# A two-layer attention block: x's rows split first and squared in the layer's head, the first weight unit in halves, the values' unit rounded ahead of the spread's copy

## The chip, the cores and the metric

The kernel runs on one core of a Trainium2 chip. Times are device microseconds of one execution, from the profile and from timed runs; the time before is the median of three runs.

## The reference

x has 512 tokens of 1024 columns, in float32. There are two layers, and each is:

```python
xn = rms_norm(x, attn_norm[l])
(nsa_q, kv_c, kv_s, kv_w, nsa_g, cq, ckv, k_rope_raw, gate_a, gate_b) = split_cols(xn @ w_in[l])
o_a = nsa_attention(...)      # compressed, selected and window branch, 8 heads of 64, keys and queries roped
o_b = mla_attention(...)      # low-rank queries and keys, 8 heads
merged = sigmoid(gate_a) * (o_a @ nsa_w_o[l]) + sigmoid(gate_b) * (o_b @ mla_w_o[l])
x = x + merged @ w_out[l]
hn = rms_norm(x, mlp_norm[l])
x = x + square(relu(hn @ w_up[l])) @ w_down[l]
```

The result is `rms_norm(x, final_norm)`. `rms_norm` divides each token by the root of its mean square and multiplies by a gain per column.

## The kernel before

x lies transposed: eight rows of tiles x[:, m, :] (128 columns by 512 tokens). A product of float32 is made of three products of rounded parts: each operand is split into a rounded part (hi, ACT's copy) and a rest (lo, what is missing, VectorE or POOL), and `three` (L1374 to L1377) adds hi*hi, hi*lo and lo*hi. x is scaled by the norm's gain and split into xg; its root mean square per token is not applied to xg but to the products, with rs, a tile that holds 1/root for every token in all partitions.

Weights come in units of 128x1024 floats (512 KB). SP loads them into two slots (`stage`), ACT rounds one into `wsplit` (`split_hi`, L599), VectorE, for some POOL, writes the rest (`split_lo`, L927, L492), and a tile of eight rows, so 24 products, uses it up (`tile`, `project`). A slot is loaded anew when its unit is split, a split begins when the unit two before it is used up. Small units have slots of their own (`stage_n`). The order of the units at the head of a layer is written out in PREFIX: KC, VC (keys and values of the compressed branch), KS, V0 (first half of the values), KW, V1, Q0 and so on; each engine goes through PREFIX in a loop of its own, and semaphores alone tie the engines together.

The start: ACT's queue loads x in four transfers of two rows, SP's the first unit, then the second once x's third transfer has landed, then two small units once the last has. POOL's queue loads the parameters (par_all) first and, once x's second transfer has landed, three constants (constf, cmasks, rope). ACT splits unit 0, then, for each row of x, squares it into F (L605) and rounds it into xg (L606); VectorE adds the square to the sum in F[:, 2] (L938) and writes the row's rest (L931). KC's tile takes each row as its rest is there. Then VectorE waits for all three constants and casts the masks (L957). At the end of a layer the same row loop (`square`, `norm_sum`) follows each row's last addition into x, for the next layer's norm.

The head of a layer, in order: ACT and VectorE split VC's unit. TensorE does KC's tile, then four products of the sum of squares with ones (`mean_square`, L1395, eight instructions), so that the mean square lies in SB[1]. ACT takes the root (`root`, L610), VectorE the reciprocal and a diagonal tile (`norm_diagonals`), TensorE spreads it over all partitions (`spread`, L1400) before VC's sixth row, and ACT copies it into rs (L614). VectorE multiplies rope's tables by rs (L1211), then KC's tile by a table (`cosines`, L977); ACT copies KC's tile with its halves exchanged (`swap`, L635); VectorE rotates and adds (L981, L989); ACT copies the tokens of the compressed blocks (`copies`, L670), VectorE adds the position codes (`blocks`, L1009), and the same goes on for KS, VC and KW, with the units' splits between these steps in the order of PREFIX. ACT rounds V0's unit between the swap of KC and the copies; POOL writes its rest (L492).

After the last layer TensorE turns x (L1772), 22 of the transposes stand ahead of `mean_square(L * 2)`, and ACT and VectorE scale the turned tiles by 1/root and send them out.

Of the kernel before, what the change touches and what calls it, by code (L numbers as in the profile page):

```python
# [12 lines left out]
P = 128  # L13
L = 2
# [142 lines left out]
ROPED = [("KC", 0), ("KS", 0), ("KW", 0), ("Q", 0), ("Q", 1), ("Q", 2), ("Q", 3)]  # L157

# [43 lines left out]
def build(nc, units, units_n, params, x_in, tables, cf32, cmasks, gates_dram, out):  # L202
    ctx = ExitStack()
    with ctx:
# [159 lines left out]
        s_x = sems("s_x0", "s_x1", "s_x2", "s_x3")  # L364
# [56 lines left out]
        def _(sp):  # L421
# [7 lines left out]
            for slot in range(2):  # L429
                if slot == 1:  # L430
                    sp.wait_ge(s_x[2], 16)
                sp.dma_start(stage[:, slot, :], units[slot]).then_inc(s_w[slot], 16)
            sp.wait_ge(s_x[3], 16)
# [29 lines left out]
        def _(pool):  # L463
            pool.dma_start(par_all[:, :], params).then_inc(s_params, 16)
# [131 lines left out]
        def _(act):  # L596
# [4 lines left out]
            def square(n, m, x_ready, gain):  # L601
                act.wait_ge(s_gfree, x_ready)
                if m >= 3:
                    act.wait_ge(s_sqadd, n * KT + (m - 1))
                act.activation(F[:, m % 2 if m > 0 else 2, :], x[:, m, :], ACT.Square).then_inc(s_sq, 1)  # L605
                act.activation(xg[:, 0, m, :], x[:, m, :], ACT.Copy, scale=gain).then_inc(s_xhi, 1)  # L606
# [9 lines left out]
            for i in range(4):  # L616
                act.dma_start(x[:, 2 * i:2 * i + 2, :], x_in[:, 2 * i:2 * i + 2, :]).then_inc(s_x[i], 16)
            act.wait_ge(s_eps, 1)
            act.activation(nmx[:, 0:1], eps, ACT.Sqrt)
            split_hi(0, 0)  # L620
            act.wait_ge(s_params, 16)
            for m in range(KT):
                act.wait_ge(s_x[m // 2], 16)
                square(0, m, GFREE0 - KT + (m + 1), par_all[:, PR_ATTN + m:PR_ATTN + m + 1])
            with act.Fori(0, L) as l:
# [169 lines left out]
                split_hi(l, 1)  # L795
                act.wait_ge(s_par, l + 1)
                act.wait_ge(s_init, 2)
                root(l * 2)
                for u, item in enumerate(PREFIX):
                    name, i = item  # L800
                    if u in BN and item != ("GATE", FIRST_GATE - 1):
                        split_hi(l, BIG[BN[u] + 2])
                    if u == 0:
                        spread(l * 2)
                    if name == "VC":
                        copies(0)
# [25 lines left out]
                    if item in ROPED:  # L832
                        swap(ROPED.index(item))
# [58 lines left out]
                for m in range(KT):  # L892
                    split_hi(l, U_OUT + m + 2)
                    square(l * 2 + 1, m, l * NG + (G_OUT + m + 1 + GFREE0), par[:, PR_MLP + m:PR_MLP + m + 1])
# [16 lines left out]
                for m in range(KT):  # L911
                    if m < KT - 1:
                        split_hi(l, NU - KT + m + 2)
                    square(l * 2 + 2, m, (l + 1) * NG + (GFREE0 - KT + m + 1), nextgain[:, m:m + 1])
# [7 lines left out]
        def _(dve):  # L922
# [10 lines left out]
            def norm_sum(n, m, gain):  # L933
                dve.wait_ge(s_sq, n * KT + (m + 1))
                if m > 0:
                    if m > 1:
                        dve.wait_ge(s_sqadd, n * KT + m)
                    dve.tensor_tensor(F[:, 2, :], F[:, 2, :], F[:, m % 2, :], ALU.add).then_inc(s_sqadd, 2 if m == 1 else 1)  # L938
                dve.wait_ge(s_xhi, n * KT + (m + 1))
                rest(xg[:, 1, m, :], x[:, m, :], gain, xg[:, 0, m, :]).then_inc(s_xlo, 1)  # L940

# [11 lines left out]
            split_lo(0, 0)  # L953
            for m in range(KT):
                norm_sum(0, m, par_all[:, PR_ATTN + m:PR_ATTN + m + 1])
            dve.wait_ge(s_const, 48)
            dve.tensor_copy(constb[:, :, :].rearrange("p c n -> p (c n)"), F[:, 4, 0:3 * P]).then_inc(s_masks, 1)  # L957
            with dve.Fori(0, L) as l:
# [239 lines left out]
                split_lo(l, 1)  # L1198
                dve.wait_ge(s_xlo, l * 16 + 8)
# [128 lines left out]
                for m in range(KT):  # L1328
# [4 lines left out]
                    norm_sum(l * 2 + 1, m, par[:, PR_MLP + m:PR_MLP + m + 1])  # L1333
# [39 lines left out]
        def _(pe):  # L1373
# [18 lines left out]
            def mean_square(n):  # L1392
                pe.wait_ge(s_sqadd, n * KT + KT)
# [9 lines left out]
            with pe.Fori(0, L) as l:  # L1403
# [156 lines left out]

                for item in PREFIX:
# [178 lines left out]
                def up(f):  # L1740
                    for m in range(KT):
# [9 lines left out]
                        if isinstance(f, int) and m == 0:  # L1751
                            mean_square(l * 2 + 1)
# [22 lines left out]

            pe.wait_ge(s_gfree, L * NG + (GFREE0 - KT + 7))
# [4 lines left out]
            mean_square(L * 2)  # L1781
# [122 lines left out]
```

## Time and profile before

| | |
|---|---|
| three runs, us | 1549.37, 1550.97, 1550.94; median 1550.94 |
| profiled execution, us | 1549.4; its span 1547.5, mean granted clock 0.997 |
| busy share of the span | TensorE 97%, VectorE 58%, ACT 47%, POOL 28% |
| chain that ended last | TensorE 80%, issue 9%, VectorE 3%, POOL 3%, ACT 2%, DMA 1% |
| HBM | 143.78 MB read, 10.49 MB written |

PE is TensorE, PEld its weight loads, DVE VectorE, ACT ScalarE, POOL GpSimd, SP the engine that issues most transfers; L605 is line 605 of the kernel. A product of 128x512 is shown with 0.39 us but follows the one before after 0.23, as products are pipelined. A busy TensorE is therefore not proof of full use, and a wait of another engine costs nothing by itself.

### The profile page before, as it was taken

How to read it: one execution, taken by the hardware profiler on the slowest of the kernel's cores; microseconds unless marked ns; L12 is line 12 of the kernel's file. 1: busy time of each engine (PE TensorE's matmuls, PEld its weight loads, DVE VectorE, ACT ScalarE, POOL GpSimd, SP SyncE). 2: the span in 40 equal slices, each digit the busy share in tenths (PEclk: the TensorE clock that was granted, in tenths of full speed). 3: DMA queues.
4: the chain of work that ended last, by engine and by line, in shares of the span. 5: the costliest groups of instructions: out<-in, count | busy, mean ns of one | idle time of the engine just before them, and what ended most of it. 6: DMA issues, size and time to landing. Idle time of an engine off the chain costs nothing.

```text
span 1547.5 us, 23290 instructions
## 1 busy us (share of the span) xinstructions
PE 1508.3 (97%) x7404; PEld 1260.6 (81%) x7404; DVE 890.0 (58%) x1537; ACT 723.9 (47%) x1316; POOL 437.4 (28%) x456
## 2 busy tenths in 40 slices
PE   6999999999999999999999999999999999999997
PEld 5888888888888888888888788787878888888886
DVE  6765755766654444535556757566675535354455
ACT  6753777874432222222366547777744212222233
POOL 1301666775010100101021036767730201010011
PEclk9999999999999999999999999999999999999999
DMA  5333212125222222322324422111352222223223
GB/s 194 109 130 123 91 67 76 42 89 173 100 95 96 95 95 95 96 95 99 105 69 136 150 82 83 56 69 57 96 176 96 96 95 96 101 94 104 95 95 109
DMA packets 43273, 155.56 MB, mean 101 GB/s; under 512 B 5312, under 2 KB 5312, under 8 KB 43168
## 3 DMA queue, kind: packets, MB, share of 16 engines
q1 hardware_dynamic: 36864, 133.19, 25.6%
q0 software_dynamic: 5728, 19.00, 3.6%
q10 hardware_dynamic: 576, 2.10, 0.4%
q8 instruction: 51, 0.84, 0.2%
q14 instruction: 54, 0.44, 0.1%
HBM read 143.78 MB, written 10.49 MB: 100 GB/s over the span
## 4 chain that ended last, share of the span: by engine, by line
PE 80%; issue 9%; DVE 3%; POOL 3%; ACT 2%; DMA 1%; POOLq 0%; DVEq 0%; ACTq 0%
PE G L1375 13%; PE G L1377 13%; PE G L1376 13%; PE O L1377 8%; PE O L1376 8%; PE O L1375 8%; PE O L1648 3%; PE T L1624 3%; PE S L1599 2%; PE T L1375 1%; PE T L1376 1%; PE T L1377 1%; POOL wsplit L492 1%; PE O L1450 1%; DVE F L1326 1%
## 5 line engine op out<-in xcount | busy, mean ns | idle before, releaser
L599 ACT ACTIVATE wsplit<-stage 128x1024 fp32r<-128x1024 f32 x229 | 242.4, 1058 | 608.9 <-PE G L1377 280.4
L927 DVE TENSOR_TENSOR wsplit<-stage,wsplit 128x1024 fp32r<-128x1024 f32 x181 | 264.3, 1460 | 70.7 <-ACT wsplit L599 64.1
L1375 PE MATMUL G<-xg,wsplit 128*128 128x512 f32 x592 | 238.6, 403 | 12.4 <-DVE xg L931 10.8
L585 POOL TENSOR_TENSOR F<-Y 128x512 f32<-128x512 f32 x64 | 68.4, 1069 | 637.3 <-DVE Y L1343 637.3
L1377 PE MATMUL G<-xg,wsplit 128*128 128x512 f32 x592 | 231.6, 391 | 0.0
L1376 PE MATMUL G<-xg,wsplit 128*128 128x512 f32 x592 | 231.6, 391 | 0.0
L492 POOL TENSOR_TENSOR wsplit<-stage,wsplit 128x1024 fp32r<-128x1024 f32 x48 | 116.1, 2419 | 138.3 <-ACT wsplit L599 137.8
L1134 DVE CUSTOM_DVE_ANT_0 F<-S,F 128x512 f32<-128x512 f32 x192 | 93.7, 488 | 101.6 <-PE S L1599 64.4
L1375 PEld LDWEIGHTS G<-xg,wsplit 128*128 128x128 f32 x592 | 111.6, 189 | 37.2 <-DVE xg L931 13.8
L754 ACT ACTIVATE F<-F,nmx 128x512 f32<-128x512 f32 x192 | 107.7, 561 | 64.9 <-DVE nmx L1134 63.1
L1377 PEld LDWEIGHTS G<-xg,wsplit 128*128 128x128 f32 x592 | 111.4, 188 | 24.4
L1376 PEld LDWEIGHTS G<-xg,wsplit 128*128 128x128 f32 x592 | 111.7, 189 | 20.7 <-issue 1.0
L1375 PE MATMUL G<-area,wsplit 128*128 128x512 f32 x320 | 124.7, 390 | 0.1
L1375 PE MATMUL O<-area,wsplit 128*128 128x512 f32 x320 | 124.5, 389 | 0.0
L1376 PE MATMUL G<-area,wsplit 128*128 128x512 f32 x320 | 124.5, 389 | 0.0
L1377 PE MATMUL O<-area,wsplit 128*128 128x512 f32 x320 | 124.5, 389 | 0.0
L1377 PE MATMUL G<-area,wsplit 128*128 128x512 f32 x320 | 124.5, 389 | 0.0
L1376 PE MATMUL O<-area,wsplit 128*128 128x512 f32 x320 | 124.5, 389 | 0.0
L1144 DVE TENSOR_TENSOR area_b<-T,area_b 128x512 fp32r<-128x512 f32 x192 | 92.8, 483 | 25.1 <-ACT area_b L749 22.3
L1375 PE MATMUL O<-xg,wsplit 128*128 128x512 f32 x256 | 99.6, 389 | 0.0
L1376 PE MATMUL O<-xg,wsplit 128*128 128x512 f32 x256 | 99.6, 389 | 0.0
L1377 PE MATMUL O<-xg,wsplit 128*128 128x512 f32 x256 | 99.6, 389 | 0.0
(286 smaller groups left out, 3001.9 us busy)
## 6 DMA issues: line engine op xcount, KB each, us to landing
stage<-units SPq DMA_DIRECT2D x230, 512.0 KB, 3.3
stage_n<-units_n SPq DMA_DIRECT2D x22, 512.0 KB, 3.3
gates<-Y POOLq DMA_DIRECT2D x32, 256.0 KB, 2.7
E<-gates POOLq DMA_DIRECT2D x24, 256.0 KB, 3.7
x<-x_in ACTq DMA_DIRECT2D x4, 512.0 KB, 7.1
F<-gates POOLq DMA_DIRECT2D x8, 256.0 KB, 3.8
rope<-tables POOLq DMA_DIRECT2D x1, 768.0 KB, 7.1
out<-F SPq DMA_DIRECT2D x3, 256.0 KB, 2.2
```

Source lines behind the costliest of these rows:

```text
L492: pool.tensor_tensor(wslot(u)[:, 1, :], staged(u), wslot(u)[:, 0, :], ALU.subtract)\
L585: pool.tensor_tensor(F[:, m % 2, :], Y[:, m % 2, :], Y[:, m % 2, :], ALU.mult)\
L599: act.activation(wslot(u)[:, 0, :], staged(u), ACT.Copy).then_inc(s_whin if u in SN else s_whi, 1)
L754: act.activation(prob(i, w), prob(i, w), ACT.Exp, bias=nmx[:, i % 4:i % 4 + 1], scale=-1.0, accum_out=sums[:, i % 4:i % 4 + 1]).then_inc(s ...
L927: dve.tensor_tensor(wslot(u)[:, 1, :], staged(u), wslot(u)[:, 0, :], ALU.subtract)\
L1134: dve.tensor_tensor_reduce(prob(i, w), score_tile(i), maskrow[:, S - w:S], -1.0, 1e38, ALU.add, ALU.min, nmx[:, i % 4:i % 4 + 1]).then_inc ...
L1144: dve.tensor_tensor(pt_view(slot, 1, qt), tp_view(j % 2, qt), pt_view(slot, 0, qt), ALU.subtract)\
L1375: pe.matmul(dst, a(0), b(0), start=first, stop=False)
L1376: pe.matmul(dst, a(0), b(1), start=False, stop=False)
L1377: return pe.matmul(dst, a(1), b(0), start=False, stop=last)
L1624: ins = pe.transpose(TP[j % 2][:, kt * P:(kt + 1) * P], prob(j, S)[:, kt * P:(kt + 1) * P], ident)
L1648: ins = pe.matmul(dst[:, kt * P:S], v, PT[:, slot, c, kt * S:(kt + 1) * S - kt * P], start=opens and c == 0, stop=closes(j) is not None an ...
```

## The change

x's first two rows come one by one on ACT's queue, the parameters, the first unit in halves, the other rows in pairs and the second unit on SP's, in this order, with no wait between them. POOL's constants wait for the rows 4 and 5. Before the layers, rows are only rounded and their rests written, and the two halves of the first unit are split behind rows 0 and 1. The squares and their sum, for the attention's norm, are made at the head of each layer, behind the split of VC's unit and ahead of that of KS's; the mean square follows VC's tile and the spread comes in KS's, before its fifth row. ACT rounds V0's unit, then copies the spread, then swaps KC. At the end of a layer the squares remain, but the last one is not added to the sum; after the last layer TensorE makes the mean square of the sum and of the last square in two groups.

```diff
@@ SP
+            sp.dma_start(par_all[:, :], params).then_inc(s_params, 16)
+            sp.dma_start(stage[:, 0, 0:512], units[0][:, 0:512]).then_inc(s_wfirst, 16)
+            sp.dma_start(stage[:, 0, 512:1024], units[0][:, 512:1024]).then_inc(s_w[0], 16)
+            for i in range(1, 4):
+                sp.dma_start(x[:, 2 * i:2 * i + 2, :], x_in[:, 2 * i:2 * i + 2, :]).then_inc(s_x[i + 1], 16)
+            sp.dma_start(stage[:, 1, :], units[1]).then_inc(s_w[1], 16)
+            sp.wait_ge(s_x[4], 16)
@@ POOL
-            pool.wait_ge(s_x[1], 16)
+            pool.wait_ge(s_x[3], 16)
@@ ACT, before the layers
+            def row_square(l, n, m):
+                if m >= 3:
+                    act.wait_ge(s_sqadd, l * SQADD + (n * KT + m - 1))
+                act.activation(F[:, m % 2 if m > 0 else 2, :], x[:, m, :], ACT.Square).then_inc(s_sq, 1)
...
             for m in range(KT):
-                act.wait_ge(s_x[m // 2], 16)
-                square(0, m, GFREE0 - KT + (m + 1), par_all[:, PR_ATTN + m:PR_ATTN + m + 1])
+                act.wait_ge(s_x[m if m < 2 else m // 2 + 1], 16)
+                row_hi(m, par_all[:, PR_ATTN + m:PR_ATTN + m + 1])
+                if m == 0:
+                    act.wait_ge(s_wfirst, 16)
+                    act.activation(wslot(0)[:, 0, 0:512], staged(0)[:, 0:512], ACT.Copy).then_inc(s_hifirst, 1)
+                if m == 1:
+                    act.wait_ge(s_w[0], 16)
+                    act.activation(wslot(0)[:, 0, 512:1024], staged(0)[:, 512:1024], ACT.Copy).then_inc(s_whi, 1)
@@ ACT, head of a layer
                 split_hi(l, 1)
+                for m in range(KT):
+                    row_square(l, 0, m)
+                split_hi(l, BIG[2])
                 act.wait_ge(s_par, l + 1)
                 act.wait_ge(s_init, 2)
                 root(l * 2)
                 for u, item in enumerate(PREFIX):
                     name, i = item
-                    if u in BN and item != ("GATE", FIRST_GATE - 1):
+                    if 0 < u and u in BN and item != ("GATE", FIRST_GATE - 1):
                         split_hi(l, BIG[BN[u] + 2])
-                    if u == 0:
+                    if name == "VC":
                         spread(l * 2)
-                    if name == "VC":
+                        swap(0)
                         copies(0)
...
-                    if item in ROPED:
+                    if item in ROPED and u > 0:
                         swap(ROPED.index(item))
@@ ACT, end of a layer
+                act.wait_ge(s_sqadd, l * SQADD + SQADD)
+                act.wait_ge(s_sq, l * SQ + SQ)
@@ VectorE, before the layers
-            split_lo(0, 0)
             for m in range(KT):
-                norm_sum(0, m, par_all[:, PR_ATTN + m:PR_ATTN + m + 1])
+                row_lo(0, m, par_all[:, PR_ATTN + m:PR_ATTN + m + 1])
+                if m == 0:
+                    dve.wait_ge(s_hifirst, 1)
+                    first_lo(0).then_inc(s_lofirst, 1)
+                if m == 1:
+                    split_rounded(dve, 0, 0)
+                    second_lo(0).then_inc(s_wlo[0], 1)
             dve.wait_ge(s_const, 48)
             dve.tensor_copy(constb[:, :, :].rearrange("p c n -> p (c n)"), F[:, 4, 0:3 * P]).then_inc(s_masks, 1)
@@ VectorE, head of a layer
                 split_lo(l, 1)
+                for m in range(KT):
+                    row_sum(l, 0, m)
                 dve.wait_ge(s_xlo, l * 16 + 8)
...
+                split_lo(l, BIG[2])
                 dve.wait_ge(s_par, l + 1)
                 norm_diagonals(l * 2)
                 for u, item in enumerate(PREFIX):
                     name, i = item
                     if u == 0:
-                        split_lo(l, BIG[2])
                         dve.wait_ge(s_rs, l * 2 + 1)
@@ VectorE, end of a layer
-                    down(QUARTERS - 1, k, k < KT - 1)
-                    norm_sum(l * 2 + 2, k, nextgain[:, k:k + 1])
+                    down(QUARTERS - 1, k, k < KT - 2)
+                    if k == KT - 2:
+                        split_rounded(dve, l, NU)
+                        first_lo(NU).then_inc(s_lofirst, 1)
+                        second_lo(NU).then_inc(s_wlo[BN[NU] % 2], 1)
+                    if k < KT - 1:
+                        row_sum(l, 2, k)
+                    row_lo(l * 2 + 2, k, nextgain[:, k:k + 1])
@@ TensorE, head of a layer
+                def rows_in(k):
+                    if k == 4:
+                        unit(UNIT["KC", 0])
+                    pe.wait_ge(s_xlo, l * 16 + (k + 1))
...
                     elif name == "KC":
-                        project(item, lambda k: pe.wait_ge(s_xlo, l * 16 + (k + 1)))
+                        pe.wait_ge(s_lofirst, l + 1)
+                        free(item)
+                        tile(g_tile(item)[:, :], UNIT[item], xg, rows_in)
+                    elif name == "VC":
+                        project(item)
                         pe.wait_ge(s_init, 2)
                         pe.wait_ge(s_const, 48)
-                        mean_square(l * 2)
-                    elif name == "VC":
-                        project(item, lambda k: spread(l * 2) if k == 5 else None)
+                        mean_square(l, 0)
+                    elif name == "KS":
+                        project(item, lambda k: spread(l * 2) if k == 4 else None)
@@ TensorE, after the layers
-            mean_square(L * 2)
+            pe.wait_ge(s_sqadd, L * SQADD)
+            last_squares(F[:, 2, :], True)
+            pe.wait_ge(s_sq, L * SQ)
+            last_squares(F[:, 1, :], False).then_inc(s_ms, 1)
```

`row_hi` is the second half of `square` (L606), `row_sum` and `row_lo` the two halves of `norm_sum`, `first_lo` and `second_lo` write the rest of 512 columns each, and `last_squares` is the loop of `mean_square` for one tile, adding to the same columns.

## Rows read from the trace of the kernel before

**Rows 1.** The page, part 4: the chain that ended last, by engine.

```profile
PE 80%; issue 9%; DVE 3%; POOL 3%; ACT 2%; DMA 1%; POOLq 0%; DVEq 0%; ACTq 0%
```

**Rows 2.** Waits of TensorE, 0 to 130: total us, times, longest us.

```profile
PE G L1375 <- DVE xg L931: 10.8, 5, 9.6
PE S L1426 <- POOL wsplit L492: 1.5, 1, 1.5
```

**Rows 3.** Timeline, first 25 us: start us, us, engine, line, operation, idle before.

```profile
8.84 0.75 DVE L931 SCALAR_TENSOR_TENSOR xg<-x,par_all,xg 128x512 fp32r<-128x512 f32 x1
...
9.64 0.79 PE L1375 MATMUL G<-xg,wsplit 128*128 128x512 f32 x1 [9.64 <-DVE xg L931]
...
11.94 0.63 PE L1377 MATMUL G<-xg,wsplit 128*128 128x512 f32 x1
...
15.95 0.71 ACT L606 ACTIVATE xg<-x,par_all 128x512 fp32r<-128x512 f32 x1
...
17.69 0.75 DVE L931 SCALAR_TENSOR_TENSOR xg<-x,par_all,xg 128x512 fp32r<-128x512 f32 x1
...
18.36 0.35 DVE L957 CAST constb<-F 128x384 bf16<-128x384 f32 x1
...
18.62 1.22 DVE L927 TENSOR_TENSOR wsplit<-stage,wsplit 128x1024 fp32r<-128x1024 f32 x1
...
24.72 0.60 ACT L614 ACTIVATE rs<-S 128x512 f32<-128x512 f32 x1 [3.20 <-PE S L1400]
```

**Rows 4.** Timeline, first 13 us: issues of transfers by POOL and SP.

```profile
8.24 0.55 POOL L468 DMA_DIRECT2D constf<-cf  x1 [5.13 <-DMA x<-x_in]
...
9.31 0.53 POOL L470 DMA_DIRECT2D rope<-tables  x1
...
10.48 1.36 SPq L435 DMA_DIRECT2D stage_n<-units_n  x2
```

**Rows 5.** The page, part 6: size and median us to landing.

```profile
rope<-tables POOLq DMA_DIRECT2D x1, 768.0 KB, 7.1
```

**Rows 6.** Timeline, head of layer 1.

```profile
778.89 0.95 PE L1395 MATMUL S<-ones,F 128*128 128x1 f32 x8
...
778.94 1.23 DVE L927 TENSOR_TENSOR wsplit<-stage,wsplit 128x1024 fp32r<-128x1024 f32 x1 [2.46 <-ACT wsplit L599]
...
780.29 0.49 PE L1375 MATMUL G<-xg,wsplit 128*128 128x512 f32 x1 [0.45 <-DVE wsplit L927]
...
783.81 1.02 PE L1400 MATMUL S<-F,ones 128*128 128x512 f32 x2
...
784.86 0.60 ACT L614 ACTIVATE rs<-S 128x512 f32<-128x512 f32 x1 [3.04 <-PE S L1400]
```

**Rows 7.** Timeline, from rs to the query tile Q0, layer 1, then layer 0.

```profile
791.50 0.63 ACT L670 ACTIVATE E<-F 64x512 f32<-64x512 f32 x1 [0.40 <-DVE F L989]
...
809.72 1.71 DVE L927 TENSOR_TENSOR wsplit<-stage,wsplit 128x1024 fp32r<-128x1024 f32 x1
...
811.55 0.49 PE L1375 MATMUL G<-xg,wsplit 128*128 128x512 f32 x1 [0.51 <-DVE wsplit L927]
...
51.38 0.49 PE L1375 MATMUL G<-xg,wsplit 128*128 128x512 f32 x1 [0.48 <-DVE wsplit L927]
```

**Rows 8.** Timeline, the tail.

```profile
1536.24 0.69 DVE L938 TENSOR_TENSOR F<-F 128x512 f32<-128x512 f32 x1 [0.78 <-ACT F L605]
...
1536.87 0.27 PE L1772 MATMUL O<-constf,rs 128*128 128x128 f32 x1
...
1536.99 1.05 PE L1395 MATMUL S<-ones,F 128*128 128x1 f32 x8
...
1538.92 0.27 PE L1772 MATMUL S<-constf,kpe 128*128 128x128 f32 x1
```

**Rows 9.** Windows: us, busy us (count) by engine, then TensorE's granted clock, DMA.

```profile
849.00:850.00 1.00, 1.00 (x5) 1.00 (x6) 0.00 (x0) 0.80 (x3) 0.00 (x0) 0.50 0.00 0
1541.00:1542.00 1.00, 0.00 (x0) 0.00 (x0) 0.32 (x1) 0.01 (x1) 0.88 (x2) 0.83 1.08 401
```

More of the change, by code:

```diff
@@ L599, in split_hi, with row_hi, square @@
                 act.activation(wslot(u)[:, 0, :], staged(u), ACT.Copy).then_inc(s_whin if u in SN else s_whi, 1)
-            def square(n, m, x_ready, gain):
+            def row_square(l, n, m):
+                if m >= 3:
+                    act.wait_ge(s_sqadd, l * SQADD + (n * KT + m - 1))
+                act.activation(F[:, m % 2 if m > 0 else 2, :], x[:, m, :], ACT.Square).then_inc(s_sq, 1)
+            def row_hi(m, gain):
+                act.activation(xg[:, 0, m, :], x[:, m, :], ACT.Copy, scale=gain).then_inc(s_xhi, 1)
+            def square(l, n, m, x_ready, gain):
                 act.wait_ge(s_gfree, x_ready)
[L603 to L606, printed above, removed]
+                row_square(l, n, m)
+                row_hi(m, gain)
             def root(n):
@@ L893, in _ @@
                     split_hi(l, U_OUT + m + 2)
-                    square(l * 2 + 1, m, l * NG + (G_OUT + m + 1 + GFREE0), par[:, PR_MLP + m:PR_MLP + m + 1])
+                    square(l, 1, m, l * NG + (G_OUT + m + 1 + GFREE0), par[:, PR_MLP + m:PR_MLP + m + 1])
                 def up(f):
@@ L913, in _ @@
                         split_hi(l, NU - KT + m + 2)
-                    square(l * 2 + 2, m, (l + 1) * NG + (GFREE0 - KT + m + 1), nextgain[:, m:m + 1])
+                    square(l, 2, m, (l + 1) * NG + (GFREE0 - KT + m + 1), nextgain[:, m:m + 1])
+                act.wait_ge(s_sqadd, l * SQADD + SQADD)
+                act.wait_ge(s_sq, l * SQ + SQ)
             root(L * 2)
@@ L931, in rest, with row_sum, row_lo, first_lo @@
                 return dve.scalar_tensor_tensor(out_ap, full, scale, hi, ALU.mult, ALU.subtract)
-            def norm_sum(n, m, gain):
-                dve.wait_ge(s_sq, n * KT + (m + 1))
+            def row_sum(l, n, m):
+                dve.wait_ge(s_sq, l * SQ + (n * KT + m + 1))
                 if m > 0:
                     if m > 1:
-                        dve.wait_ge(s_sqadd, n * KT + m)
+                        dve.wait_ge(s_sqadd, l * SQADD + (n * KT + m))
                     dve.tensor_tensor(F[:, 2, :], F[:, 2, :], F[:, m % 2, :], ALU.add).then_inc(s_sqadd, 2 if m == 1 else 1)
+            def row_lo(n, m, gain):
                 dve.wait_ge(s_xhi, n * KT + (m + 1))
                 rest(xg[:, 1, m, :], x[:, m, :], gain, xg[:, 0, m, :]).then_inc(s_xlo, 1)
+            def first_lo(u):
+                return dve.tensor_tensor(wslot(u)[:, 1, 0:512], staged(u)[:, 0:512], wslot(u)[:, 0, 0:512], ALU.subtract)
+            def second_lo(u):
+                return dve.tensor_tensor(wslot(u)[:, 1, 512:1024], staged(u)[:, 512:1024], wslot(u)[:, 0, 512:1024],
+                                         ALU.subtract)
             def norm_diagonals(n):
@@ L1332, in _ @@
                     split_lo(l, U_OUT + m + 2)
-                    norm_sum(l * 2 + 1, m, par[:, PR_MLP + m:PR_MLP + m + 1])
+                    row_sum(l, 1, m)
+                    row_lo(l * 2 + 1, m, par[:, PR_MLP + m:PR_MLP + m + 1])
                 def up(f):
@@ L1390, in tile, with mean_square @@
                 ins.then_inc(s_wused, 1)
[L1392 to L1393 removed]
+            def mean_square(l, n):
+                pe.wait_ge(s_sqadd, l * SQADD + (n * KT + KT))
                 for tt in range(QT):
@@ L1774, in turn_x, with last_squares @@
                 return ins
+            def last_squares(src, first):
+                for tt in range(QT):
+                    ins = pe.matmul(SB[1][:, tt:tt + 1], src[:, tt * P:(tt + 1) * P], ones[:, 0:1],
+                                    start=first and tt == 0, stop=not first, skip_group_check=True)
+                return ins
             pe.wait_ge(s_gfree, L * NG + (GFREE0 - KT + 7))
```

17 lines of the change are left out of this document (6 added, 11 removed).

## The prediction

> **What bounds the kernel now.** I read the chain of waits on the page first: TensorE holds 80% of it [rows 1], so only what makes TensorE wait, or moves the last instructions, is worth time. Next TensorE's own waits in the first 130 us, where the edited code runs: 10.8 us for the rounding rests of x's rows (9.6 of them ahead of the first product) and 1.5 us for the values' weights, which POOL splits [rows 2]. Then the timeline of the three places touched: the start [rows 3, 4], the head of the second layer [rows 6] and the way from there to the first query tile [rows 7], last the tail [rows 8].
>
> The reader is to see in [rows 6, 7] a second path beside TensorE's: rs (the copy of the spread mean square, L614) feeds VectorE's cosines, ACT's swap, the rotation, the copies (ACT waits 0.40 for the rotation ahead of them), the blocks and the next splits, each in the code waiting for the one before. In layer 1 rs starts at 784.86 and TensorE gets the split unit of the query tile Q0 at 811.55, 26.7 us later, right behind VectorE's split, which starts at 809.72 and takes 1.71. In layer 0 it is 24.72 to 51.38, again 26.7, and there the row shows TensorE's wait for that split, 0.48 [rows 3, 7]. So this path has no slack at Q0: a later rs is a later Q0, whatever TensorE did before.
>
> **The change part by part.** The sum is made against the profiled execution's 1549.4 us (span 1547.5, 1.9 around it); the median of the runs, 1550.94, is 1.5 above it.
>
> *Start, rows split first.* Before, the first product starts at 9.64, and VectorE's rests come 1.26 us apart, as a sum stands between two (8.84 to 17.69 for seven more rows), against some 0.70 that TensorE needs for a row at full clock (VC in layer 1: 780.29 to 783.81 for five) [rows 3, 6]. Without sums and squares, and with the first half of the first unit ahead, the first product can come some 3 us earlier; one row and half a unit are half of the bytes that it waited for. But the last rows cannot come earlier: as many bytes lie ahead of them, so they land at about 10.5, where SP's wait for them ended before [rows 4]. Two rounded copies on ACT (0.71), the rest (0.75) [rows 3] and the last products behind that give KC's end at about 13.6 instead of 19.2 (the rest that starts at 17.69, and three products). By itself that would be 5.6 us.
>
> It doesn't go on. VectorE's next instruction is the wait for all three constant loads, ahead of the cast (L957), and behind it stand the split of VC's unit and all sums. POOL issues these loads after the rows; it waited for the second of four transfers (issue at 8.24) and now waits for the fourth and fifth rows, the third of the old four. Between 8.24 and 10.48 [rows 4] that is 9.4, 1.2 us later. The last load took 7.1 us from its issue at 9.31 [rows 4, 5], which ended at 16.4, hidden under the row loop that lasted to 18.4. Now it ends at about 10.5 + 7.1 = 17.6. Bounds: 16.4 (as before) and 18.5 (the last rows and the second unit now run beside it). I take 17.6, the same duration. Cast to split is 0.26 [rows 3], split to VC's first product 1.35 (778.94 to 780.29) [rows 6]: VC starts at 19.2, against 20.0 by the same count before. The row loop's gain is nearly all turned into a wait for constants.
>
> The Trainium skill bears on this in "Trainium Kernel Development and Optimization", Key Constraints: transfers from SP's, ACT's and POOL's queues run on the same 16 DMA engines and interleave, so another queue saves issue time only. By that rule, taking x from ACT's queue to SP's brings no bandwidth, and the constants meet unit 1 on the same engines: 18.5 rather than 17.6, 0.9 us on the sum. By the row it is 17.6, and that is kept.
>
> *Head of a layer, both layers.* The mean square moves from behind KC to behind VC, the spread from VC's sixth row to KS's fifth. From VC's start: 24 products 5.5, mean square 0.95, 12 products 2.75, and 1.05 from the spread's start to rs [rows 6], together 10.25. Beside VC now run, on VectorE, seven sums, each waiting for the one before (0.69 [rows 8] and some 0.05 of semaphore), 5.2; four small copies, some 0.5 as an estimate; and the split of KS's unit, 1.23. The first of them starts as VC does, so that they end 6.9 behind it, and the mean square 6.45: another 0.25, and rs comes 10.5 after VC.
> Layer 1: VC stands at 780.29 as before, since its split, at 778.94, comes after the loop's jump and not after KC; so rs 790.8 instead of 784.86, and Q0 5.9 later. Bounds 5.6 (no wait for KS's split) and 6.3 (sums at 0.8). The squares in the tail of layer 0 stay, so the head's are extra there, but beside VC they are hidden.
> Layer 0: rs 19.2 + 10.5 = 29.7 instead of 24.72, +5.0. Bounds +3.8 and +5.9 with the constants'.
>
> *Clock.* TensorE now idles from 13.6 to 19.2. Two rows speak of such gaps: the granted clock falls in the microsecond 1541 to 1542 (mean 0.83), 2 to 3 us after TensorE's last instruction at 1538.92, and it is 0.50 (1.2 GHz, the lower of its two levels) in the microsecond from 849 [rows 8, 9]. At the start six products took from 9.64 to 12.4 (the sixth begins at 11.94 and takes 0.63) [rows 3], where at 0.23 each they need 1.4: 1.3 us lost, some of it to VectorE. I put 1.2 on VC, bounds 0 and 2. The same would happen to KW, whose split waits for the same path, but there it is covered by the wait for Q0.
>
> *Values' unit rounded ahead of the spread's copy.* V0's split then comes before TensorE needs it: the 1.5 us of [rows 2] goes, in both layers. What is late next is on the path above (KW, then Q0), so it is worth nothing; were that path not there, 1.5 per layer.
>
> *Layer's end.* Two half splits for one whole, one sum less, two more waits for long finished work on ACT: 0, hidden under 5.5 us of products per tile; bounds -0.1 to 0.2.
>
> *Tail.* The last sum (0.69 from 1536.24) is replaced by eight more one-column instructions of TensorE. The sum ended as TensorE was through with its transposes (1536.87 the last row ahead), and the eight started at 1536.99 [rows 8]; so removing the sum frees nothing, and sixteen run where eight did. Their row shows 1.05 here and 0.95 in [rows 6]: the root and all behind it +0.95. Bounds 0 (were the first eight hidden) and 1.1.
>
> **Sum:** 5.0 + 1.2 + 5.9 + 0.95 = 13.05. On 1549.4 that is 1562.5, on the median 1564.0; I say 1563.
>
> **Rivals.**
> *The same without the clock's fall.* For it: gaps of 1.5 us (the values' wait) cost nothing before. Against: this gap is 5.6. With the constants at 16.4 as well: 3.8 + 5.9 + 0.95 = 10.65, 1560.1 to 1561.6.
> By the Trainium skill, "TensorE: Matmul & The Clock Gate", HAM oscillation, a wait for DMA long enough drops the clock and the products behind it start at half rate; that speaks for the forecast, and the tail's row agrees with it (0.83 at 1541) [rows 9].
> *The constants don't bind.* If the last load lands by 13.5, VC waits for its own unit only (rests through at 12.8, rounding and split 2.3 behind), starts at 15.2, and rs is at 25.7, +1.0: 1.0 + 5.9 + 0.95 = 7.85, 1557.3 to 1558.8. Against it: 1 MB asked for at 9.4 would have to come in 4 us, where it took 8 from the first issue.
> *More clock.* A fall that reaches Q0, or another like that at 849 [rows 9]: 1.5 per layer, 16.05, 1565.5 to 1567.0.
> *The gain reaches the end.* If the path from rs can be shortened because ACT no longer rounds V0's unit in its middle, and Q0 is bound by TensorE again, the start keeps KC's 5.6 and the values' 1.5 twice, less the tail's 0.95: 7.65 faster, 1541.8 to 1543.3. It decides at Q0: rs to Q0 would have to fall from 26.7 to under 21. Against it: that rounding stands between swap and copies, and the copies still wait 0.40 for the rotation [rows 7], so nothing comes out of the path.
> *The change does part of what it says.* If only the first layer keeps its gain (constants early, first product early by 5) and layer 1 pays, the two meet at about +1: 1550 to 1552.
>
> **How the numbers follow.** Forecast 0.45, without the clock 0.2, constants not binding 0.11, more clock 0.1, gain through 0.08, meeting 0.06. The range goes from a us under the second rival's lower time to the third's upper: 1556 to 1567. A measurement of this kernel tells 0.2%, 3.1 us, from no change. Faster 0.08, same 0.06, slower 0.86.
>
> **What would show it.** The first product before 7.5 and KC through by 14.5; a wait of VectorE for a DMA ahead of the cast, and VC not before 18; rs at about 29 to 31 and 790.5 to 791.2; TensorE waiting for VectorE's split ahead of KW and of Q0 in both layers, some 5 us and 1 us in layer 1; no wait for POOL's split ahead of V0; sixteen one-column instructions ahead of the root, 1 us later against the last tile. It is wrong if Q0 comes less than 26 us after rs, or if rs in layer 1 is before 788.

## The result and the profile after

The changed kernel takes 1563.96 us (median of five runs, 1563.67 to 1565.5), the kernel before 1549.73 (five runs): a ratio of 1.0092 [1.008, 1.0104], so 14.2 us slower between the medians. The forecast was 1563.0 (1556 to 1567). The profiled execution of the changed kernel took 1565.5 (span 1563.7), the longest of its five, against 1549.4 before: 16.1 us between the two profiles. The sums below are made between these two.

The page's chain of the changed kernel, part 4, the counterpart of [rows 1]:

```profile
PE 86%; issue 4%; DVE 3%; POOL 3%; ACT 2%; DMA 1%; POOLq 0%; DVEq 0%; SPq 0%; ACTq 0%
```

TensorE's share rose from 80 to 86% and that of issue fell from 9 to 4, some 100 and 80 us: far more than the 16 us lost, so the chain was followed by another way through long stretches that the change does not touch. This line does not say where the time went. TensorE's waits do. Of the changed kernel, 0 to 130 us (total us, times, longest us), against [rows 2]:

```profile
PE G L1419 <- DVE wsplit L966: 7.2, 1, 7.2
PE G L1419 <- DVE wsplit L947: 5.2, 2, 4.6
PE T L1419 <- DVE wsplit L947: 4.8, 1, 4.8
```

The first line is the new start, 7.2 instead of 9.6. The second is VC (4.6) and Q0 (0.6), the third KW; none of these was more than 0.5 before. The wait for POOL's split, 1.5, is gone. The timeline of the start, with [rows 3, 4] as its counterpart (start us, us, engine, line, operation, and in brackets the idle time before and what ended it):

```profile
7.18 0.79 PE L1419 MATMUL G<-xg,wsplit 128*128 128x512 f32 x1 [7.18 <-DVE wsplit L966]
...
8.57 4.07 DVE L951 SCALAR_TENSOR_TENSOR xg<-x,par_all,xg 128x512 fp32r<-128x512 f32 x6 [0.35 <-ACT xg L611]
...
9.37 0.70 POOL L472 DMA_DIRECT2D constf<-cf  x1 [7.53 <-DMA x<-x_in]
...
10.61 0.53 POOL L474 DMA_DIRECT2D rope<-tables  x1
...
11.18 0.63 PE L1419 MATMUL G<-xg,wsplit 128*128 128x512 f32 x1
...
11.61 0.63 PE L1420 MATMUL G<-xg,wsplit 128*128 128x512 f32 x1
...
12.03 0.49 PE L1421 MATMUL G<-xg,wsplit 128*128 128x512 f32 x1
...
14.92 0.39 PE L1421 MATMUL G<-xg,wsplit 128*128 128x512 f32 x1
...
18.21 0.36 DVE L992 CAST constb<-F 128x384 bf16<-128x384 f32 x1 [5.58 <-DMA rope<-tables]
18.57 1.23 DVE L947 TENSOR_TENSOR wsplit<-stage,wsplit 128x1024 fp32r<-128x1024 f32 x1
...
19.93 0.79 PE L1419 MATMUL G<-xg,wsplit 128*128 128x512 f32 x1 [4.62 <-DVE wsplit L947]
...
20.95 0.63 PE L1421 MATMUL G<-xg,wsplit 128*128 128x512 f32 x1
21.37 0.63 PE L1419 MATMUL G<-xg,wsplit 128*128 128x512 f32 x1
...
28.27 0.95 PE L1439 MATMUL S<-ones,F 128*128 128x1 f32 x8
```

KC is through at 15.3, but VectorE stands before its cast for 5.58 us until rope has landed. VC's unit is split behind that, and VC starts at 19.93, against 20.12 in the kernel before. VC itself then takes 8.3 us (19.93 to 28.27) instead of 5.5. The windows say why (us, busy us and count by engine, the granted clock, DMA share, GB/s):

```profile
11.00:12.00 1.00, 1.00 (x3) 0.74 (x3) 1.00 (x3) 0.99 (x3) 0.14 (x1) 1.00 0.89 189
...
18.00:19.00 1.00, 0.00 (x0) 0.00 (x0) 0.79 (x2) 0.00 (x0) 0.00 (x0) 1.00 0.27 107
20.00:21.00 1.00, 1.00 (x3) 0.81 (x4) 0.96 (x2) 0.57 (x1) 0.00 (x0) 0.50 0.06 20
25.00:26.00 1.00, 1.00 (x4) 0.77 (x4) 1.00 (x3) 0.00 (x0) 0.00 (x0) 0.56 0.00 0
26.00:27.00 1.00, 1.00 (x6) 0.83 (x5) 0.27 (x1) 0.00 (x0) 0.00 (x0) 1.00 0.00 0
```

TensorE idled from 15.3 to 19.93. The granted clock, still 1.00 in the microsecond from 18, was 0.50 (1.2 GHz) when VC began; of the microsecond from 25 most was low (0.56), and from 26 it was 1.00 again. So thirteen of VC's 24 products follow one another 0.43 us apart, at half rate, and the last ten, from 25.99 on, 0.23 apart.

The way from rs to Q0 in layer 0 and the head and Q0 of layer 1, the counterparts of [rows 6, 7]:

```profile
33.00 0.60 ACT L624 ACTIVATE rs<-S 128x512 f32<-128x512 f32 x1 [2.53 <-PE S L1444]
...
46.31 0.77 PE L1419 MATMUL T<-xg,wsplit 128*128 128x512 f32 x1 [4.83 <-DVE wsplit L947]
...
59.97 0.49 PE L1419 MATMUL G<-xg,wsplit 128*128 128x512 f32 x1 [0.56 <-DVE wsplit L947]
...
782.68 0.39 PE L1419 MATMUL G<-xg,wsplit 128*128 128x512 f32 x1
...
789.37 5.13 DVE L958 TENSOR_TENSOR F<-F 128x512 f32<-128x512 f32 x7
789.58 0.49 PE L1419 MATMUL G<-xg,wsplit 128*128 128x512 f32 x1 [1.29 <-DVE wsplit L947]
...
799.91 0.60 ACT L624 ACTIVATE rs<-S 128x512 f32<-128x512 f32 x1 [2.57 <-PE S L1444]
...
813.18 0.80 PE L1419 MATMUL T<-xg,wsplit 128*128 128x512 f32 x1 [4.79 <-DVE wsplit L947]
...
826.86 0.49 PE L1419 MATMUL G<-xg,wsplit 128*128 128x512 f32 x1
```

One row of the kernel before is wanted beside these, KC's first product in layer 1 (timeline of TensorE):

```profile
773.45 0.39 PE L1375 MATMUL G<-xg,wsplit 128*128 128x512 f32 x1
```

rs to Q0 is 26.97 and 26.95 us, against 26.66 and 26.69 before: the path from rs kept its length to 0.3 us. TensorE waits on it ahead of KW in both layers and, in layer 0, ahead of Q0 (0.56). In layer 1 no wait stands ahead of Q0: VectorE's split of its unit ends at 826.73, 0.13 ahead of Q0, but KW's first ten products there came 0.43 apart (granted clock 0.50 in the microsecond from 816), so that TensorE reached the last product ahead of Q0 only at 826.52. The tail, against [rows 8]:

```profile
1549.93 0.60 PE L1825 MATMUL S<-constf,E 128*128 128x128 f32 x4
...
1552.33 1.84 PE L1831 MATMUL S<-ones,F 128*128 128x1 f32 x16
...
1554.21 0.26 ACT L620 ACTIVATE rc<-S,small 128x4 f32<-128x4 f32 x1 [2.04 <-PE S L1831]
```

The 16.1 us by stage, between the two profiles: Q0 of layer 0 comes 8.59 later (51.38 to 59.97). From there to layer 1's KC another 0.64 is lost (773.45 to 782.68 is 9.23 in all). From KC to Q0 in layer 1 it is 44.18 instead of 38.10, 6.08 more. The stretch from there to the end, the tail included, takes the remaining 0.8; the tail alone is about that.

### The profile page after: what moved, and what is told of

The parts are those of the page before. It is cut to its first block, busy times and chain, and to the rows that moved or that the text cites. A ratio compares the mean times of both kernels' runs of the same rounds, so it can differ in the third digit from the quotient of the medians.

```text
span 1563.7 us, 23379 instructions
## 1 busy us (share of the span) xinstructions
PE 1517.1 (97%) x7412; PEld 1269.0 (81%) x7412; DVE 893.3 (57%) x1545; ACT 729.2 (47%) x1325; POOL 436.3 (28%) x455
## 4 chain that ended last, share of the span: by engine, by line
PE 86%; issue 4%; DVE 3%; POOL 3%; ACT 2%; DMA 1%; POOLq 0%; DVEq 0%; SPq 0%; ACTq 0%
PE G L1419 14%; PE G L1421 14%; PE G L1420 14%; PE O L1421 8%; PE O L1419 8%; PE O L1420 8%; PE O L1701 3%; PE T L1677 3%; PE T L1419 2%; PE S L1652 2%; PE T L1420 2%; PE T L1421 2%; POOL wsplit L496 1%; PE O L1494 1%; DMA rope<-tables 0%
## 5 line engine op out<-in xcount | busy, mean ns | idle before, releaser
L947 DVE TENSOR_TENSOR wsplit<-stage,wsplit 128x1024 fp32r<-128x1024 f32 x178 | 260.4, 1463 | 63.6 <-ACT wsplit L603 63.5
```

Source lines behind the costliest of these rows:

```text
L947: dve.tensor_tensor(wslot(u)[:, 1, :], staged(u), wslot(u)[:, 0, :], ALU.subtract)\
```

## The experiments

**What is the time of rs worth?** The theory has one path: rs, 26.7 us, Q0. In the kernel before, the row of VC ahead of which the spread stands moves rs and nothing else.

```diff
-project(item, lambda k: spread(l * 2) if k == 5 else None)
+project(item, lambda k: spread(l * 2) if k == 7 else None)    # spread late
+project(item, lambda k: spread(l * 2) if k == 3 else None)    # spread early
```

> The kernel before, with the spread two rows of VC's tile later (ahead of its eighth row, not its sixth). Theory (Q0 is bound by the path that starts at rs, without slack): two rows are 6 products of 0.227, so rs and with it Q0 come 1.37 us later in each layer, 2.7 in all, 1552.4 against 1549.7. Rival (TensorE's own order sets the end, and the changed kernel loses at its start and by the clock only): nothing, within 0.5 us.

> The kernel before, with the spread two rows of VC's tile earlier (ahead of its fourth row). Theory: rs and Q0 1.37 us earlier per layer, 2.7 us faster in all, 1547.0; V0's wait for POOL shrinks from 1.5 to about 0.1 and Q0's wait stays. Rival (the path from rs has slack in one direction, or TensorE's order sets the end): 0.

Late: 1553.39 against 1550.16, ratio 1.0025 [1.0016, 1.0035], 3.2 slower for 2.7. Early: 1546.67, 0.9979 [0.9969, 0.9988], 3.5 faster. rs moved from 24.72 to 25.92 in layer 0 in the one and to 23.23 in the other; in layer 1, against KC's first product, from 11.41 to 12.66 (775.98 to 788.64) and to 10.41 (773.14 to 783.55). Q0 went with it, to 53.79 and to 49.91 in layer 0 and, against KC's first product in layer 1, from 38.10 to 39.33 and to 37.10. So there is no slack on either side, and the way from rs to Q0 is what these heads wait for. Late, a part of layer 0's loss (2.41 at Q0 for 1.20 at rs) has another source, which the last experiment on the values returns to. Timeline of ACT, spread late:

```profile
42.38 1.06 ACT L599 ACTIVATE wsplit<-stage 128x1024 fp32r<-128x1024 f32 x1 [1.78 <-PE S L1429]
```

This is V1's rounding, waiting for V0's last product, as both use one slot.

A second step in the same direction put the spread ahead of VC's third row and ACT's root ahead of its wait for the parameters:

```diff
+root(l * 2)
 act.wait_ge(s_par, l + 1)
 act.wait_ge(s_init, 2)
-root(l * 2)
...
+project(item, lambda k: spread(l * 2) if k == 2 else None)
```

> The kernel before with the spread ahead of VC's third row and the root ahead of ACT's wait for the parameters. Theory: rs 2.05 us earlier per layer; TensorE's waits ahead of Q0 that depend on it (1.5 at V0 and 0.5 at Q0) go, so that Q0 comes 2.0 earlier and is then bound by TensorE: 3.9 us faster in all, 1545.8. If the diagonal tile is not ready by the third row, TensorE waits there, up to 0.3 us per layer. Rival (no path from rs): 0.

1545.56 against 1550.16, 0.997 [0.9961, 0.998]: rs at 22.54 and 781.59, Q0 at 49.26 and 808.31, 26.72 behind it in both layers.

**What did layer 0 lose?** First the wait for rope taken away: rope counts on a semaphore of its own, and VectorE waits for it only ahead of the cosines.

```diff
-pool.dma_start(rope[:, :, :], tables).then_inc(s_const, 16)
+pool.dma_start(rope[:, :, :], tables).then_inc(s_rope, 16)
...
-dve.wait_ge(s_const, 48)                  # ahead of the cast, as are TensorE's and the diagonal's
+dve.wait_ge(s_const, 32)
...
+dve.wait_ge(s_rope, 16)
 dve.tensor_tensor(cosR, cosN, rs[:, :], ALU.mult)
```

> The changed kernel, with the largest of the three constants (rope's tables, 768 KB) on a semaphore of its own, so that VectorE's cast and VC's split wait for the two small ones only (landed near 14.0 against 18.2). Theory (the wait for constants and the clock that falls in the gap make most of layer 0's loss): VC starts near 15.8, right behind KC, at the full clock and ends near 21.3 instead of 28.3, rs at about 26.0 instead of 33.0; 7 us less than the changed kernel, 1557. If the clock falls all the same: 4.1 us less, 1560. Rival (layer 0 loses by the later mean square alone, as layer 1 does): VC earlier, but rs no more than 1 us earlier, 1563.

1557.01 against 1550.42, ratio 1.0044 [1.0028, 1.0061], 7 us less than the changed kernel. Timeline of this kernel:

```profile
13.16 0.36 DVE L993 CAST constb<-F 128x384 bf16<-128x384 f32 x1 [0.78 <-DMA F<-cmasks]
...
14.88 0.49 PE L1421 MATMUL G<-xg,wsplit 128*128 128x512 f32 x1
...
25.20 0.60 ACT L625 ACTIVATE rs<-S 128x512 f32<-128x512 f32 x1 [2.56 <-PE S L1446]
...
51.77 0.49 PE L1421 MATMUL G<-xg,wsplit 128*128 128x512 f32 x1
```

VC follows KC at once and at the full rate, and Q0 stands 0.39 behind its place before. Without the wait the two sides of layer 0 nearly cancel: VC starts 5.2 us earlier than before (14.88 against 20.12), and rs comes 10.3 us behind VC's start instead of 4.6. So the wait for one 768 KB load, with the slow clock behind it, is all that layer 0 lost but for 0.39. The rest of the ratio, 6.6 us, is close to what the forecast put on layer 1 and the tail (5.9 + 0.95).

How much of that was the clock, and how much the wait itself? Eighteen more products, whose sums nothing reads, fill most of the wait ahead of VC:

```diff
 elif name == "VC":
+    for r in range(18):
+        pe.matmul(O[1][:, :], xg[:, 0, r % KT, 0:P], rows(xg, r % KT)(0), start=True, stop=True)
     project(item)
```

> The changed kernel with 18 more products between KC and VC in both layers, written to a tile that is not in use there. They fill 4.1 of the 4.6 us in which TensorE idled in layer 0. Theory (VC's 8.3 us instead of 5.5 are the granted clock's, which fell in that gap): VC still starts near 19.9 and takes 5.5, and rs comes at about 30.2 instead of 33.0 in layer 0; in layer 1 the added products are longer than the wait there and put 2.9 us on. Rival (VC is slowed by something else that runs beside it, sums or transfers): VC takes 8 us and rs stays at 33.

Timeline of TensorE, and then of ACT:

```profile
14.47 4.24 PE L1629 MATMUL O<-xg 128*128 128x512 f32 x18
...
19.94 0.49 PE L1419 MATMUL G<-xg,wsplit 128*128 128x512 f32 x1 [1.22 <-DVE wsplit L947]
...
25.51 0.95 PE L1439 MATMUL S<-ones,F 128*128 128x1 f32 x8
...
30.26 0.60 ACT L624 ACTIVATE rs<-S 128x512 f32<-128x512 f32 x1 [2.55 <-PE S L1444]
```

VC starts at the same time (19.94) and takes 5.57 instead of 8.34; its windows show a granted clock of 1.00, and rs is 2.74 earlier. The wait alone puts rs at 30.26, the clock adds the rest up to 33.00. Q0 comes earlier by as much (57.24 instead of 59.97). The one run took 1564.24, hardly less than the changed kernel's 1565.5 in its profile: the extra products also stand in layer 1, where the wait ahead of VC is only 1.29, so they delay it there (KC to Q0 46.74 instead of 44.18). By the Trainium skill, "TensorE: Matmul & The Clock Gate", HAM oscillation, a long wait lowers the clock and work behind it starts at half rate; this pair of traces agrees (8.34 with the wait, 5.57 with it filled).

Is the start worth anything by itself? The kernel before with the order of transfers, the halves and the rows rounded first, but with the squares beside the rows and the rest as it was (at a layer's end the next unit is split in halves too, as in the change):

```diff
-square(0, m, GFREE0 - KT + (m + 1), par_all[:, PR_ATTN + m:PR_ATTN + m + 1])
+act.activation(xg[:, 0, m, :], x[:, m, :], ACT.Copy, scale=...).then_inc(s_xhi, 1)
+...                                         # unit 0's halves behind rows 0 and 1
+act.activation(F[:, m % 2 if m > 0 else 2, :], x[:, m, :], ACT.Square).then_inc(s_sq, 1)
```

> The kernel before with the change's start alone: its order of transfers, x's rows rounded as they come, the first unit in halves; squares and sums stay beside the rows, mean square behind KC, spread in VC, V0's unit and the tail as before. Theory (the start's gain ends at the wait for the constants, and the loss comes from the later mean square and the clock): first product near 7.2, KC through near 17, VectorE's cast at 18.25, VC near 19.9, rs near 24.5 against 24.7; nothing won or lost beyond 1 us, 1549.7; layer 1 as before. Rival (the start itself makes layer 0's 8.6 us): 1558. Rival (the start wins what its first product wins): 1547.

1551.26 against 1550.42, 1.0004 [0.9994, 1.0014]: no difference that can be told. The first product starts at 7.04 instead of 9.64, but the cast waits for rope until 18.05 (18.36 before), the mean square behind it waits 1.05, and rs comes at 25.95. I had expected 24.5; a window at 22 shows a granted clock of 0.50 there too. In this trace Q0 of layer 0 is 1.2 later (52.60); the interval does not tell so little from nothing. From KC to Q0 in layer 1 it is 38.19, against 38.10 before and 44.18 in the changed kernel: with the squares beside the rows and the mean square behind KC, layer 1 loses nothing.

**What was the values' edit worth?** First alone, on the kernel before: V0's rounding ahead of the spread's copy.

```diff
-if u == 0:
-    spread(l * 2)
 if name == "VC":
+    spread(l * 2)
+    swap(0)
     copies(0)
...
-if item in ROPED:
+if item in ROPED and u > 0:
     swap(ROPED.index(item))
```

> The kernel before with one part of the change alone: ACT rounds V0's unit ahead of the spread's copy. Theory: that rounding waits until VC's unit is used up (VC's tile ends near 786.8 in layer 1), so rs comes at about 788.1 instead of 784.86, and Q0 3.2 us later per layer; V0 no longer waits for POOL, but that lies ahead of Q0: 6.4 us slower, 1556. Rival (what counts is V0's wait, 1.5 us per layer): 3 us faster, 1546.7.

1559.27 against 1550.16, ratio 1.0057 [1.004, 1.0074], some 9 us slower where 6.4 was expected; by the interval it is 6 to 11, so what lies between the two is read from the trace. rs is 2.7 later in layer 0 (27.43), as V0's rounding has to wait until VC has used up the slot, and 3.0 in layer 1, against KC's first product (14.45 instead of 11.41). Timeline of this kernel, ACT, then VectorE and POOL:

```profile
26.46 1.06 ACT L599 ACTIVATE wsplit<-stage 128x1024 fp32r<-128x1024 f32 x1 [5.28 <-PE G L1377]
27.43 0.58 ACT L614 ACTIVATE rs<-S 128x512 f32<-128x512 f32 x1
...
28.03 2.51 DVE L1211 TENSOR_TENSOR Y<-rope,rs 128x512 f32<-128x512 f32 x1 [5.59 <-ACT rs L614]
...
27.60 2.40 POOL L492 TENSOR_TENSOR wsplit<-stage,wsplit 128x1024 fp32r<-128x1024 f32 x1 [18.07 <-ACT wsplit L599]
```

The last two lines show a part that I had not expected. VectorE's first product with rs, 0.69 us elsewhere, took 2.51; it ended 0.54 after POOL's split of V0. In layer 1 the same two stand at 793.97 (2.50) and 793.54 (2.39), again 0.54 apart at their ends. These 1.8 us lie on the path, and rs to Q0 is 28.34 and 28.37 instead of 26.7. By the Trainium skill, "SBUF — State Buffer", SBUF: two separate sides, a VectorE operation with two SBUF inputs and a GpSimd operation that reads SBUF share a port pair that the one that starts first holds for its whole instruction. The traces agree with that, as POOL's split started 0.43 ahead in both layers, but no run here moved the two apart and left all else alone. In the changed kernel rs comes later against V0's rounding (29.41 to 33.00), and the operation has its 0.69.

Then the reverse, on the changed kernel: V0's rounding back between the swap of KC and the copies.

```diff
-if 0 < u and u in BN and item != ("GATE", FIRST_GATE - 1):
-    split_hi(l, BIG[BN[u] + 2])
 if name == "VC":
     spread(l * 2)
     swap(0)
+if 0 < u and u in BN and item != ("GATE", FIRST_GATE - 1):
+    split_hi(l, BIG[BN[u] + 2])
+if name == "VC":
     copies(0)
```

> The changed kernel with one part undone: ACT rounds V0's unit between the swap of KC and the copies again, not ahead of the spread's copy. Theory (in the changed kernel Q0 is bound by the path from rs, and V0's earlier rounding is worth nothing): V0 starts near 42.3 instead of 35.6, TensorE waits there instead of ahead of KW, Q0 within 0.5 us of the changed kernel's in both layers, 1564 within 1.5 (the clock may fall elsewhere). Rival (V0's rounding is worth what V0 moves): 13 us slower, 1577; or, worth 1.5 per layer, 1567.

1567.38 against 1549.76, ratio 1.0115 [1.01, 1.0131] where the changed kernel has 1.0092 [1.008, 1.0104]; the intervals just touch, so the traces have to tell. My expectation of no difference fell; the rival with 1.5 per layer fits: rs to Q0 is 28.36 and 28.57, 1.4 and 1.6 longer, though rs itself comes hardly later (32.26 in layer 0, and 17.36 behind KC's first product in layer 1 instead of 17.23). TensorE's waits of this kernel, 30 to 62 us, then ACT's timeline, then a window:

```profile
PE S L1471 <- POOL wsplit L496: 6.6, 1, 6.6
...
49.21 1.06 ACT L603 ACTIVATE wsplit<-stage 128x1024 fp32r<-128x1024 f32 x1 [1.86 <-PE S L1474]
...
42.00:43.00 1.00, 1.00 (x6) 1.00 (x6) 1.00 (x3) 0.94 (x1) 0.00 (x0) 0.50 0.42 82
```

TensorE has KS behind it and waits 6.6 us for V0, then does the first half of V0 at a granted clock of 0.50. V1's rounding needs V0's slot and stands on ACT between the path's swap and its copies of KS: it waits 1.86 (2.10 in layer 1), and the path with it. Up to there ACT keeps its distance from rs (the copies of KC 7.06 behind it, 7.05 in the changed kernel). So with V0 late enough TensorE's products enter the path from rs through a slot.

The slow clock has a large part in this. From V0's first product to its last it is 7.26 us here (41.63 to 48.89) and 5.63 in the changed kernel (35.57 to 41.20); at the full clock V0 would be through some 1.6 us earlier, an estimate from these rows, and little of the wait of 1.86 would be left. The run with the late spread shows the same inside one trace. TensorE waits 2.8 us for V0 in both layers there. In layer 0 the granted clock falls (0.50 in the microsecond from 36), V1's rounding waits 1.78, and rs to Q0 is 27.87. In layer 1 it does not fall, the rounding waits 0.28, and rs to Q0 is 26.67.

**The tail.** The changed kernel with the tail of before (the last sum on VectorE, eight one-column instructions):

```diff
-if k < KT - 1:
-    row_sum(l, 2, k)
+row_sum(l, 2, k)
...
-last_squares(F[:, 2, :], True)
-pe.wait_ge(s_sq, L * SQ)
-last_squares(F[:, 1, :], False).then_inc(s_ms, 1)
+mean_square(L - 1, 2)
```

> The changed kernel with the tail of the kernel before: the last square is added to the sum and eight one-column instructions stand ahead of the root instead of sixteen. Theory (the sum was hidden under TensorE's transposes): from the first transpose to the root 3.5 us as before instead of 4.3 (0.8 less), the rest unchanged. Rival (the sum is on the path, and the change's tail gains): 0.7 more.

Timeline of this kernel:

```profile
1550.62 0.60 PE L1824 MATMUL S<-constf,E 128*128 128x128 f32 x4
...
1552.21 0.69 DVE L958 TENSOR_TENSOR F<-F 128x512 f32<-128x512 f32 x1 [0.70 <-ACT F L608]
...
1553.02 0.98 PE L1438 MATMUL S<-ones,F 128*128 128x1 f32 x8
...
1554.04 0.26 ACT L620 ACTIVATE rc<-S,small 128x4 f32<-128x4 f32 x1 [1.25 <-PE S L1438]
```

From the last tile's first transposes to the root it is 3.42 us, against 4.28 in the changed kernel: the sum on VectorE ended (1552.90) as TensorE was through with its transposes, and sixteen instructions cost 0.86 more than eight. The single run's total, 1565.38, says nothing of so little.

**A version that beats both.** If the start is worth nothing only because constants and the path from rs stand behind it, it should pay once both are moved. On the kernel before: the change's start, rope apart, and the two steps that bring rs forward.

```diff
+# the change's start as in its run alone, rope on its own semaphore
+root(l * 2)                               # ahead of the wait for the parameters
...
+project(item, lambda k: spread(l * 2) if k == 2 else None)
```

> A version made of what the runs showed to pay: the kernel before, with the change's order of transfers and halves at the start (squares beside the rows, mean square behind KC), rope's tables on a semaphore of their own, the spread ahead of VC's third row and the root ahead of the wait for the parameters. Theory: layer 1 as the run with the spread two rows and more earlier (2.0 us), layer 0 with VC near 18.5 and rs near 20.9 instead of 22.5 there and 24.7 before: about 6 us faster than the kernel before, 1544. Rival (with rs so early TensorE's own order bounds layer 0, and the clock falls somewhere): no better than 1545.6.

1544.61 against 1549.76, ratio 0.9965 [0.9952, 0.9979]: 5.2 us faster than the kernel before, 19 faster than the changed one. rs stands at 21.25 and 780.07, Q0 at 48.02 and 806.81, 26.77 and 26.74 behind it. Against the version with the early spread and root alone, layer 0's Q0 is 1.2 earlier (49.26 to 48.02); between the two ratios, 0.9965 and 0.997 with overlapping intervals, that is not told apart.

## Why the prediction was right

The time and the sign came from two readings that the runs bear out: rs to Q0 is a path without slack, 26.6 to 27.0 us long wherever V0's unit kept out of it, and the mean square's move makes rs later by a number that can be counted.

**Layer 1** was the best term: 5.9 forecast, 6.08 measured to Q0, of which rs makes 5.82 (17.23 behind KC's first product instead of 11.41). From VC's first product to rs it is 10.33 (789.58 to 799.91) where 10.5 was counted, and the seven sums took 5.13 where 5.2 was. The 0.25 in that count does not follow from the numbers beside it: 6.9 less 6.45 is 0.45, and the twelve products between the mean square and the spread cover it; 0.08 was measured. The sign given for rs, 790.5 to 791.2, left out the delay of layer 0; 799.91 less the 9.23 by which KC comes later is 790.68. A wait of 1 us ahead of Q0 was to be seen in layer 1 too; there was none, as KW ran slow.

**The start** turned into a wait for constants as said: the first product at 7.18, VectorE waiting for rope, VC at 19.93 (19.2). Two sizes were off. KC's end was put at 13.6 and was 15.3: VectorE's rests were through by 12.64, but the products came 0.43 apart until 12.0. That cost nothing, as KC was not what VC waited for. The load landed 7.6 us after its issue, at 18.2; the row's 7.1 gave 17.6, and the upper bound, with the second unit loading beside it, was 18.5. The measurement lies between the two, nearer to the bound. The Trainium skill ("Trainium Kernel Development and Optimization", Key Constraints) has the queues share the same 16 DMA engines; a load that lands later than before fits that.

**The clock** is the term of the sum that was mis-sized. 1.2 us was put on VC, with 2 as the upper bound; filling the wait showed 2.74. I had sized the loss by six slow products of the start; here thirteen were slow. The traces of two variants with the same wait ahead of VC, the run with the old tail and the one with V0's unit rounded late, have VC at 7.98 and 7.96 us, so the loss is there each time, 2.4 to 2.8. With VC slow, the 0.25 for VectorE's sums did not show. rs came 8.28 later where 6.2 was forecast: 0.7 more by VC's start, 1.6 more by the clock (8.34 - 5.5 - 1.2), 0.25 less by the sums. Q0 adds 0.3 and comes 8.59 later.

**Between the layers** a term was missing: 0.64 from Q0 to layer 1's KC. The granted clock is 0.50 in the microsecond from 98, where the kernel before has 1.00, and the products there fall 1.5 us behind; a wait of 0.5 behind them in the kernel before (ahead of L1525) is gone here and gives a part back. The traces of all the runs bear this out: from Q0 to layer 1's KC it is 722.6 to 723.2 us in the seven in which the clock falls at this place, and 721.7 to 722.2 in the five in which it does not. Versions faster than the kernel before are among the seven, so this fall does not come with the change as such; what sets it off stays open.

**The values' edit** was right in its first half: no wait for POOL ahead of V0, and rs to Q0 unchanged. Its valuation was wrong. "Worth nothing" looked only at V0's wait as before, 1.5 us; in the changed kernel without the edit it is 6.6, long enough for the clock to fall, and it reaches the path through V1's slot, 1.5 per layer. The edit does not gain, it keeps the other edits from losing some 3 us more.

**The tail** was +0.95 and measured 0.78 between the two profiles, 0.86 by experiment.

**The sum**, 13.05, is 3.1 below the profiled pair (2.4 of layer 0, 0.64 behind it, the rest small) and 1.2 below the medians. The profiled execution is 1.5 above its median, and where the clock fell in the other four has no trace; so how much of the 3.1 is in every run is open. That the forecast stands within 1 us of the median, though its terms fell short by 3.1 in the profiled pair, is partly luck.

Of the rivals, that the constants don't bind fell by VectorE's 5.58 us; its price was good, as the run that made it true took 1557.0 where 1557.3 to 1558.8 was worked out. That the gain reaches the end fell by rs to Q0, 26.97, and that the two layers meet at no change by the 8.59 lost in layer 0. That the clock does not fall was refuted by VC's 8.34 against 5.57. More clock came true in part: the profiled execution has one fall that the forecast did not count, the one at 98, and took 1565.5, the lower end of that rival's range; it left 0.64 at layer 1's KC, not 1.5.

## What to carry to other kernels

Before moving a step that a second path hangs on, find where that path meets the bounding engine and measure its slack there; here a microsecond on rs was close to a microsecond of time, and the spread three rows earlier with the root ahead of a wait gained what a rebuilt start did not. A wait for several loads on one semaphore costs what the latest costs: give a load that is needed later its own. A wait of the bounding engine can cost more than its length, as the 4.6 us here made the tile behind them 2.8 us longer. An edit "worth nothing" is worth that against the old cover only; ask what it is worth with the other edits in place.

## What the runs showed of the hardware

At the start a product lasts 0.63 us and follows the one before after 0.43, until 12.0: as long and as far apart as in VC, where the granted clock is 0.50. Yet the window at 11 shows 1.00. By their spacing these products ran at the lower level, and so did the six of [rows 3] until 12.4, of which I had put a part down to VectorE. The Trainium skill, "TensorE: Matmul & The Clock Gate", What's actually happening, calls the throttled clock the default that activity releases; the spacing agrees with it, the clock's row does not. The trace's first record of the clock stands at 12.23, where the spacing changes; ahead of it the row shows 1.00 without one. For the first products of a kernel the spacing is the surer reading.

An operation of VectorE over two SBUF tiles took 2.51 us instead of 0.69 beside a split on POOL, in both layers, with its end 0.54 after POOL's.
